# A decoder step whose sample states are read before their decay, with the prompt's state, memory keys and sums of squares rearranged

## The chip, the cores and the metric

One core of a Trainium2 chip runs the whole program; the other seven are idle. The metric is the device time of one execution in microseconds (us). PE is TensorE, ACT ScalarE, DVE VectorE, POOL GpSimd, SP SyncE. Everything is float32 but the routing's gather.

## The reference

One layer of a hybrid decoder runs over two groups of tokens with the same weights: 256 prompt tokens and 8 sample tokens with states of their own (264 columns in all). Three mixers work in parallel: a gated linear recurrence, retention with four heads, and attention on 256 memory tokens. Then comes a mixture of 32 experts. What the change touches, cut short:

```python
mkv = rmsnorm(mem_prompt, norm_mem[layer]) @ w_mem_kv[layer]     # memory keys and values, also outputs
...
def step(s, inp):                                                # retention; a sample has one step, c = 1
    qc, kc, vc = inp
    att = jnp.einsum('bhnk,bhmk->bhnm', qc, kc) * dmask
    o = (jnp.einsum('bhnm,bhmv->bhnv', att, vc)
         + jnp.einsum('bhnk,bhkv->bhnv', qc * q_decay[..., None], s))
    s = s * s_decay[:, None, None] + jnp.einsum('bhmk,bhmv->bhkv', kc * k_decay[..., None], vc)
    return s, o
...
o = o * lax.rsqrt(jnp.mean(o * o, axis=-1, keepdims=True) + EPS)
```

For a sample and a head, with decay γ, the new state is S' = γS + k vᵀ and the output is qᵀS', which is also γ qᵀS + (q·k) v. A state is 256 x 512 for each of 8 samples and 4 heads, 16 MB in all, and is read, updated and written back. The prompt's state is Kᵀ (decayed) times V, 256 x 512 for each head, and is only an output.

## The kernel before, in words

Activations lie feature by feature on the 128 partitions, eight tiles of 128 features (KT) by 264 tokens. A weight chunk is 1024 x 256 (1 MB, 2048 columns of a partition); SP loads 76 of them in order through a ring of five (`slot` tiles 0 to 4, L710), each when the last task that used its place has been evacuated. `project` (L912, L921) makes 128 output features of a chunk in 8 products for 264 columns, each two instructions on PE.

The mixer's order of work is one list, `tensor_order()` (L248 on), written out by hand. PE, ACT and DVE each run through this list and do their part of each task, in the order of the list, and wait by semaphores. So an engine can't pass a task of its own that waits. `weave(main, side)` spreads the side tasks evenly among the main ones. Tasks of the kinds of PROJECTIONS use PSUM banks 0 to 3 in turn, the others 4 to 6, the running sums `sc` and `so` bank 7.

The start: `mem_sq` squares the memory tokens on ACT and sums them over partitions with a matrix of ones on PE (`column_sums`, L931, 8 products); ACT takes the root, DVE the reciprocal (L1530), and DVE scales `memT` (L1532). Then `mk` and `mv` (L962) make keys and values in rows of tokens, and `mkT` (L985) transposes the keys. `x_sq` (L931 too) does the same for the tokens' norm.

The sample states in retention: a half state s (0 to 15) is a sample and two of its heads, 1 MB, in one of three buffers `st`. POOL runs a loop of its own beside the list (L841 to L854): `load_state` (L825) brings a half state, `v_broadcast` brings the value row to one partition with a small DMA (L831), waits for it and copies it to all partitions (L835), and L850 stores the updated half state. In turn s it waits for the update of s, stores s, broadcasts for s+2 and then loads s+2, once the store of s-1 has landed. Task `sd` is the decay on ACT (L1248 as every activation, two of 128x1024) and the update on DVE (L1685, four of 128x512). Task `so` reads the updated state on PE (L1117): four products of 512 columns with q in 8 columns of `QM`, which write the partitions of head h from 32h on, so the two heads of a half state have column groups of their own. `soT` (L1125) transposes the sum back.

The prompt in retention: `att` (L1083, L1086; masked on DVE, L1675) and `o` (L1096, L1097; evacuated by ACT) per head, and `S` (L1105), two products of 512 columns for each of eight blocks of the prompt's state, which ACT copies to `S_st` and stores itself (L1384). The gates `ga` and `gc` are evacuated by ACT, `lru_out` and `mem_out` by DVE. These tasks, `ret` and `so` are woven together in the stage from 321.5 to 519 us; the head of it reads `ga0 sd0 o00 sd1 ga1 o01 so0 ga2 o02 sd2 ga3 o03 so1`.

After the branches come `gb` with the norm of the retention output (`oq` squares on ACT, `on` sums four tiles on PE, L931), the swish gate `g`, the output products, and the last norm. Then the routing (`router_products`, L604 to L629; the masks on DVE, L1759 to L1804; the exact token rows in three bfloat16 parts by ACT and POOL, L874, L880) and the gather of the first four experts' tokens (L646). SP preloads three experts of six 1 MB tiles (L735) in tiles 0 to 17 as soon as the mixer has left them, and after that each part of expert e when expert e-3 has used its place (L742). PE's expert products are L662 and L672.

## Time and profile before

| what | us |
|---|---|
| median of 3 runs | 1208.26 |
| lowest, highest | 1199.17, 1208.51 |
| the profiled execution | 1210.12 |
| its span in the profile | 1208.3 |
| PE, DVE, ACT, POOL busy in the span | 990.0, 361.8, 226.5, 100.8 |
| DMA | 343.8 MB, 285 GB/s over the span |
| chain that ended last | PE 56%, SP's queue 21%, DMA 10%, DVE 7% |

The page has one profiled execution; times within it are counted from the start of its span. A busy share is an average over stages which are bound by different things, so the rows below are read by stage. PEclk is the clock that was granted to PE: 1.00 is 2.4 GHz, 0.50 is 1.2 GHz. An idle time in brackets is that of the engine just before the group, with what ended it. A wait of several semaphores is put down to the one that came last. In a timeline a matmul's time runs to its modelled end; in the chain it runs to the start of the next piece.

### The profile page before, as it was taken

The page shows a single profiled execution, that of the slowest core. Times are in us where ns is not written, and L with a number is a line of the kernel's source. Part 1 is how long each engine was busy: PE and PEld are TensorE (multiplying, and loading weights), DVE is VectorE, ACT ScalarE, POOL GpSimd, SP SyncE. Part 2 cuts the span into 40 slices and gives each one's busy share as a digit, 9 for nine tenths or more (in the row PEclk, how much of TensorE's full clock was granted, in tenths as well). Part 3 has the DMA queues.
Part 4 walks back from the last instruction along what each step waited for, and adds up shares of the span by engine and source line. Part 5 has one row for each costly group of instructions (what it writes and reads, how often), then busy time and mean ns, then how long its engine had stood idle before and what let it go on. Part 6 is the DMA issues. An engine that isn't in the chain of part 4 may idle for free.

```text
span 1208.3 us, 16392 instructions
## 1 busy us (share of the span) xinstructions
PE 990.0 (82%) x7006; PEld 723.0 (60%) x7006; DVE 361.8 (30%) x660; ACT 226.5 (19%) x465; POOL 100.8 (8%) x122
## 2 busy tenths in 40 slices
PE   6999999999996999999999947766667666666764
PEld 5888888778764775688888825433333333333333
DVE  1201583376223333423211163211135111111113
ACT  2111213204412222243100041101010101010102
POOL 0001121000123232200000041000000000000000
PEclk9999999999998999999999978999997989988788
DMA  9764557494667989833534964999999999999992
GB/s 289 244 234 158 175 180 273 162 292 115 216 204 248 300 246 304 285 122 124 192 123 139 382 278 184 417 417 416 416 417 417 416 417 416 417 416 417 417 415 81
DMA packets 138826, 343.80 MB, mean 285 GB/s; under 512 B 7640, under 2 KB 91864, under 8 KB 122360
## 3 DMA queue, kind: packets, MB, share of 16 engines
q1 hardware_dynamic: 123136, 287.94, 63.4%
q0 software_dynamic: 14464, 52.68, 12.8%
q10 hardware_dynamic: 1152, 2.10, 0.5%
q8 instruction: 58, 0.95, 0.3%
q14 instruction: 16, 0.13, 0.0%
HBM read 320.46 MB, written 22.20 MB: 284 GB/s over the span
## 4 chain that ended last, share of the span: by engine, by line
PE 56%; SPq 21%; DMA 10%; DVE 7%; issue 3%; ACT 2%; POOL 1%; DVEq 0%; ACTq 0%; POOLq 0%
PE psum L912 34%; SPq L742 21%; DMA arena<-in_w_up 8%; PE psum L962 5%; PE psum L662 3%; PE psum L921 2%; PE psum L1117 2%; DMA arena<-arena 2%; PE psum L672 2%; PE psum L931 1%; PE psum L646 1%; ACT arena L1248 1%; PE psum L1105 1%; DVE arena L1584 1%; DMA arena<-in_state_ret 1%
## 5 line engine op out<-in xcount | busy, mean ns | idle before, releaser
L912 PE MATMUL psum<-arena 128*128 128x264 f32 x2048 | 475.7, 389 | 0.0
L912 PEld LDWEIGHTS psum<-arena 128*128 128x128 f32 x2048 | 388.3, 191 | 82.2 <-issue 18.6
L662 PE MATMUL psum<-arena 128*32 128x256 f32 x2048 | 146.0, 435 | 114.7 <-DMA arena<-in_w_up 114.0
L662 PEld LDWEIGHTS psum<-arena 128*32 128x32 f32 x2048 | 78.4, 122 | 175.1 <-issue 151.2
L1248 ACT ACTIVATE arena<-psum 128x264 f32<-128x264 f32 (+5 forms) x180 | 75.7, 434 | 358.6 <-PE psum L912 251.9
L1248 ACT ACTIVATE arena<-arena 128x1024 f32<-128x1024 f32 (+7 forms) x67 | 58.7, 903 | 165.1 <-DVE arena L1725 84.8
L1685 DVE SCALAR_TENSOR_TENSOR arena<-arena 128x512 f32<-128x512 f32 x64 | 52.9, 888 | 116.0 <-ACT arena L1248 100.0
L1871 DVE SCALAR_TENSOR_TENSOR arena<-arena,psum 128x128 f32<-128x128 f32 x32 | 9.2, 289 | 231.3 <-ACT arena L1460 231.3
L672 PE MATMUL psum<-arena 128*32 128x256 f32 x1024 | 66.7, 405 | 11.7 <-ACT arena L1472 11.7
L1176 PE MATMUL psum<-arena 128*128 128x264 f32 x112 | 41.9, 458 | 24.3 <-DVE arena L1883 24.3
L962 PE MATMUL psum<-arena 128*128 128x256 f32 x256 | 56.3, 380 | 3.1 <-DVE arena L1532 3.1
L672 PEld LDWEIGHTS psum<-arena 128*32 128x32 f32 x1024 | 31.4, 115 | 41.7 <-ACT arena L1472 22.2
L962 PEld LDWEIGHTS psum<-arena 128*128 128x128 f32 x256 | 48.3, 190 | 9.7 <-issue 3.4
L1460 ACT ACTIVATE arena<-psum 128x128 f32<-128x128 f32 x32 | 8.9, 277 | 234.2 <-PE psum L662 234.2
L646 PEld LDWEIGHTS psum<-arena 128*128 128x128 bf16 x576 | 38.1, 108 | 18.0 <-issue 18.0
L646 PE MATMUL psum<-arena 128*128 128x128 bf16 x576 | 43.1, 239 | 2.0 <-DVE arena L1819 2.0
L1176 PEld LDWEIGHTS psum<-arena 128*128 128x128 f32 x112 | 18.0, 203 | 39.4 <-DVE arena L1883 36.6
L1826 DVE COPY arena<-psum 32x256 f32<-32x256 f32 x32 | 13.5, 421 | 77.2 <-PE psum L672 77.2
L1883 DVE TENSOR_TENSOR arena<-arena,psum 128x264 f32<-128x264 f32 x56 | 24.0, 428 | 40.4 <-PE psum L1176 40.4
L835 POOL PARTITION_BROADCAST arena<-arena x16 | 23.6, 1475 | 118.1 <-DMA arena<-arena 118.1
L1117 PE MATMUL psum<-arena 128*8 128x512 f32 x128 | 30.2, 593 | 3.4 <-DVE arena L1685 3.4
L921 PE MATMUL psum<-arena 128*128 128x264 f32 x128 | 29.8, 386 | 0.0
(236 smaller groups left out, 701.1 us busy)
## 6 DMA issues: line engine op xcount, KB each, us to landing
arena<-in_w_gate SPq DMA_DIRECT2D x64, 1024.0 KB, 23.1
arena<-in_w_up SPq DMA_DIRECT2D x64, 1024.0 KB, 22.6
arena<-in_w_down SPq DMA_DIRECT2D x64, 1024.0 KB, 23.0
arena<-in_w_in SPq DMA_DIRECT2D x48, 1024.0 KB, 5.3
arena<-in_state_ret POOLq DMA_DIRECT2D x16, 1024.0 KB, 6.7
out_ret_s<-arena POOLq DMA_DIRECT2D x16, 1024.0 KB, 8.5
arena<-in_w_mem_kv SPq DMA_DIRECT2D x8, 1024.0 KB, 9.6
arena<-in_cache_mem_k POOLq DMA_DIRECT2D x8, 1024.0 KB, 5.9
```

The costliest lines, as they stand in the source:

```text
L646: mm = pe.matmul(psum[:, 5 + k // 4, (k % 4) * P:(k % 4 + 1) * P], xr[x][:, t, k * P:(k + 1) * P], Sb[:, t, :], start=t == 0 and x == 0, s ...
L662: mm = pe.matmul(psum[32 * a:32 * a + SLOTS, bank, 0:256], tokens[:, 4 * half + k, SLOTS * j:SLOTS * (j + 1)], w[:, :, k, P * a:P * (a + 1 ...
L672: mm = pe.matmul(psum[32 * a:32 * a + SLOTS, bank, 0:256], hidden[:, SLOTS * (2 * half + f):SLOTS * (2 * half + f + 1)], w[:, f, 256 * a:2 ...
L742: sp.dma_start(into(s, i), expert_part(e, i)).then_inc(chunk_loaded[s], 16)
L912: mm = pe.matmul(ps(task)[:, 0:T], w[:, k, (i % 2) * P:(i % 2 + 1) * P], rhs[:, k, :], start=k == 0, stop=k == KT - 1 and not two)
L921: mm = pe.matmul(ps(task)[:, 0:T], w[:, k, (i % 2) * P:(i % 2 + 1) * P], rhs[:, KT + k, :], start=False, stop=k == KT - 1)
L962: mm = pe.matmul(ps(task)[:, 0:256], memT[:, k, m * P:(m + 1) * P], w[:, k, :], start=k == 0, stop=k == KT - 1)
L1117: mm = pe.matmul(psum[32 * h:32 * h + NS, 7, :], QM[:, 2 * h + i, b, :], st[:, s % 3, 2 * h2 + i, :], start=b == 0 and i == 0, stop=b == N ...
L1176: pe.matmul(psum[:, 7, 0:T], yS[:, (q - 1) % 2, d * P:(d + 1) * P], SwT[:, (q - 1) % 2, :], start=True, stop=True).then_inc(scatter_full, 1)
L1248: steps.did(nc.scalar.activation(out, in_, func, **kw), sem)
L1685: did(V.scalar_tensor_tensor(x, vb[:, s % 2, h2 * DV:(h2 + 1) * DV], kT[:, 2 * (2 * hp + h2) + i, TP + b:TP + b + 1], x, ALU.mult, ALU.add ...
L1883: V.tensor_tensor(x_res[:, d, :], x_res[:, d, :], psum[:, 7, 0:T], ALU.add).then_inc(scatter_added, 1)
```

## The change

1. *Sample states read undecayed.* `so` now waits for the load of the half state, not for its update. ACT's decay waits until `so` has read. The order in the list becomes read s+1, then decay and update s. The decay factor goes into a constant matrix `place`, by which `soT` gathers the parts, and (q·k) v is added (`qk`, `pqk`, `qkb`, `vqk`). `QM` gets 16 columns for each of a half state's four 128-row tiles, and each tile writes its own group of 32 partitions. POOL's row copies (`v_row`) are issued two turns ahead with two places; the loop around them is not in the diff and stays as it is.
2. *The prompt's state in the routing gap.* The `S` tasks leave the list. `prompt_state` makes the eight blocks between the transposes of `router_products`, ACT copies them into the place of `v_rows`, and SP stores them. `v_rows` and `k_rows` move to weight tiles 15 to 17, so the last three tiles of expert 2 are loaded after these stores. Experts 0, 1, 2 have tiles 6 to 11, 0 to 5, 12 to 17 now.
3. *Memory products on rows not normed.* DVE scales the memory tokens by the channel weights only (`memS`); keys are made transposed at once, and DVE multiplies them by the norm while it evacuates them; the values get it from a column (`mrow`) on ACT. `mkT` is gone, and the output of the keys is transposed on the host. SP loads the first weights between the halves of the memory tokens.
4. *Squares pre-added.* DVE adds the tiles of squares (`add_squares`), and PE sums one tile instead of eight or four.

With `att` h+1 ahead of `o` of h, in two buffers. The new list of the stage begins `ga0 so0 att1 so1 ga1 o00 sd0 ga2 so2 ga3 o01 sd1 ga4 so3 ga5 o02 sd2 ga6 o03 so4 ga7 sd3 lru_out0 att2 so5 lru_out1 sd4`, and ends `mem_out3 sd13 mem_out4 o32 so15 mem_out5 sd14 mem_out6 o33 sd15 mem_out7`.

```diff
-    ret = []
+    ret = [("att", 0)]
     for h in heads:
-        ret += [("att", h)] + [("o", h, j) for j in range(4)] + [("S", h, i) for i in range(2)]
-
-    so = [("sd", 0)]
+        ret += ([("att", h + 1)] if h + 1 < HEADS else []) + [("o", h, j) for j in range(4)]
+
+    so = [("so", 0)]
     for s in range(2 * NS):
-        so += ([("sd", s + 1)] if s + 1 < 2 * NS else []) + [("so", s)]
+        so += ([("so", s + 1)] if s + 1 < 2 * NS else []) + [("sd", s)]
...
-        [("mem_sq",)] + t("mk", 8)[:2] + [("xq",)] + t("mk", 8)[2:4] + [("x_sq",), ("lam",)] + t("mk", 8)[4:]
-        + weave(t("mv", 8), t("mkT", 4)) + t("mq", 8) + t("mqs", 2)
+        t("mk", 8)[:2] + [("mem_sq",), ("xq",)] + t("mk", 8)[2:4] + [("mrow",)] + t("mk", 8)[4:6]
+        + [("x_sq",), ("lam",)] + t("mk", 8)[6:] + t("mv", 8) + t("mq", 8) + t("mqs", 2)
...
+        def prompt_state(pe, n):
+
+            h, i = divmod(n, 2)
+            if n == 0:
+                read(pe, ("kr", 1, 1))
+                read(pe, ("vr", 1, 3))
+            if n >= 4:
+                pe.wait_ge(state_kept, n - 3)
+            for m in range(2):
+                mm = pe.matmul(psum[:, 4 + n % 4, :], k_rows[:, m, (2 * h + i) * P:(2 * h + i + 1) * P],
+                               v_rows[:, m, h * DV:(h + 1) * DV], start=m == 0, stop=m == 1)
+            mm.then_inc(state_full, 1)
...
+                for s in {3: (0, 1), 4: (2, 3), 5: (4, 5, 6, 7)}.get(u, ()):
+                    prompt_state(pe, s)
...
+            sp.dma_start(chan, dram["chan"]).then_inc(chan_in, 16)
             for h in range(2):
                 sp.dma_start(memT[:, 4 * h:4 * h + 4], dram["memT"].rearrange("(k p) n -> p k n", p=P)[:, 4 * h:4 * h + 4]).then_inc(mem_in[h], 16)
+                if h == 0:
+                    sp.dma_start(slot[:, 0, :].rearrange("p (k n) -> p k n", k=KT), chunks[0]).then_inc(
+                        chunk_loaded[0], 16)
...
+            for e, i in [(0, i) for i in range(6)] + [(1, 5), (2, 0), (2, 1), (2, 2)] + [(1, i) for i in range(5)]:
...
+            for n in range(2 * HEADS):
+                h, i = divmod(n, 2)
+                sp.wait_ge(state_kept, n + 1)
+                sp.dma_start(outs["ret_p"][h, i * P:(i + 1) * P, :], kept_state(h, i)).then_inc(s_out, 16)
+            sp.wait_ge(s_out, 16 * 2 * HEADS)
+            for i in range(3, PARTS):
+                s = tile_at(2, i)
+                sp.dma_start(into(s, i), expert_part(2, i)).then_inc(chunk_loaded[s], 16)
...
+            def v_row(s):
+
+                b, hp = n_state(s)
+                if s >= 2:
+                    pool.wait_ge(v_bcast, s - 1)
+                pool.dma_start(v_row0[:, s % 2, :], vs_rows[b:b + 1, hp * D:(hp + 1) * D]).then_inc(v_row_in[s % 2], 16)
+
             def v_broadcast(s):
...
+                pool.wait_ge(v_row_in[s % 2], 16 * (s // 2 + 1))
                 if s >= 2:
                     pool.wait_ge(st_updated, s - 1)
-                nc.gpsimd.partition_broadcast(vb[:, s % 2, :], v_row0[0:1, :], P).then_inc(v_bcast, 1)
+                nc.gpsimd.partition_broadcast(vb[:, s % 2, :], v_row0[:, s % 2, :], P).then_inc(v_bcast, 1)
+                if s + 2 < 2 * NS:
+                    v_row(s + 2)
...
-                for k in range(n):
...
+                pe.wait_ge(squares_added, n)
                 begin(task)
...
+                end(task, pe.matmul(ps(task)[:, 0:cols], ones, src[:, 0, 0:cols], start=True, stop=True))
...
-                    pe.wait_ge(st_updated, s + 1)
+                    pe.wait_ge(q_placed, 2)
+                    pe.wait_ge(st_in[s % 3], 16 * (s // 3 + 1))
+                    for g in range(4):
+
+                        mm = pe.matmul(psum[32 * g:32 * g + 2 * NS, 7, :], QM[:, 4 * hp + g, b, :], st[:, s % 3, g, :],
+                                       start=s == 0, stop=s == 2 * NS - 1)
+                    mm.then_inc(st_read, 1)
...
                     act.wait_ge(st_in[s % 3], 16 * (s // 3 + 1))
+                    act.wait_ge(st_read, s + 1)
...
+            def add_squares(x, n):
+
+                while n > 1:
+                    n //= 2
+                    v(V.tensor_tensor(x[:, 0:n, :], x[:, 0:n, :], x[:, n:2 * n, :], ALU.add),
+                      squares_added if n == 1 else None)
```

## Rows read from the trace of the kernel before

**Rows 1.** by stage: start and end, length, busy (x) by engine, PEclk, DMA, GB/s

```profile
0.00:76.50 76.50, 66.17 (x305) 57.70 (x306) 13.29 (x39) 16.98 (x29) 1.82 (x6) 1.00 0.76 241
...
321.50:519.00 197.50, 182.59 (x781) 127.56 (x780) 64.64 (x92) 47.88 (x73) 51.52 (x60) 0.97 0.78 262
...
696.00:738.30 42.30, 18.93 (x134) 12.05 (x132) 27.74 (x67) 14.08 (x25) 16.63 (x17) 0.68 0.46 187
...
738.30:1181.00 442.70, 288.82 (x3692) 164.55 (x3696) 90.47 (x235) 50.34 (x139) 0.00 (x0) 0.90 1.01 412
```

**Rows 2.** waits within 321.5 to 519: total us, times, longest

```profile
POOL arena L835 <- DMA arena<-arena: 118.1, 16, 9.7
...
DVE arena L1685 <- ACT arena L1248: 100.0, 13, 16.3
```

**Rows 3.** timeline of POOL: start, us, engine, line, what [idle before it, releaser]

```profile
401.14 1.30 POOL L835 PARTITION_BROADCAST arena<-arena  x1 [8.30 <-DMA arena<-arena]
...
402.27 0.81 POOL L825 DMA_DIRECT2D arena<-in_state_ret  x1
...
404.46 0.76 POOL L850 DMA_DIRECT2D out_ret_s<-arena  x1 [1.39 <-DVE arena L1685]
...
405.21 0.53 POOL L831 DMA_DIRECT2D arena<-arena  x1
...
410.88 1.31 POOL L835 PARTITION_BROADCAST arena<-arena  x1 [5.14 <-DMA arena<-arena]
```

**Rows 4.** chain that ended last, in order of time, around 400: start, us, what

```profile
395.54 3.56 PE psum L912 x16
...
399.11 0.43 PE psum L1096 x2
...
399.54 0.22 PE psum L1097 x2
...
399.76 1.82 PE psum L1117 x8
...
408.89 1.72 PE psum L1105 x4
```

**Rows 5.** timeline of PE, an expert's gate and up products

```profile
738.33 3.66 PE L662 MATMUL psum<-arena 128*32 128x256 f32 x64 [0.73 <-ACT arena L1442]
```

**Rows 6.** timelines of ACT and DVE: a copy of `o`, a decay, an update

```profile
389.35 0.38 ACT L1248 ACTIVATE arena<-psum 128x256 f32<-128x256 f32 x1 [1.86 <-PE psum L1097]
...
398.38 2.00 ACT L1248 ACTIVATE arena<-arena 128x1024 f32<-128x1024 f32 x2 [2.42 <-DMA arena<-in_state_ret]
...
434.82 2.74 DVE L1685 SCALAR_TENSOR_TENSOR arena<-arena 128x512 f32<-128x512 f32 x4 [7.31 <-ACT arena L1248]
```

**Rows 7.** line L825, the eleven loads of state from 380 to 519

```profile
DMA to landing us min/median/max: 5.7/6.6/9.0
```

**Rows 8.** windows across a stop of PE, and PE's line that ends it

```profile
376.00:382.00 6.00, 0.00 (x0) 0.00 (x0) 4.15 (x5) 1.99 (x3) 2.13 (x3) 0.52 0.24 61
...
382.00:386.20 4.20, 4.17 (x11) 3.38 (x12) 0.43 (x1) 1.10 (x2) 1.08 (x2) 0.50 0.97 389
...
382.03 1.22 PE L1096 MATMUL psum<-arena 128*128 128x256 f32 x2 [9.29 <-DVE arena L1675]
```

**Rows 9.** timeline of PE at the start: key and value products, queries

```profile
15.85 14.05 PE L962 MATMUL psum<-arena 128*128 128x256 f32 x64 [3.07 <-DVE arena L1532]
...
76.49 3.72 PE L912 MATMUL psum<-arena 128*128 128x264 f32 x16
```

**Rows 10.** timeline of PE, one sum of squares of the retention output

```profile
526.40 1.95 PE L931 MATMUL psum<-arena 128*128 128x264 f32 x8
```

**Rows 11.** timelines of PE and SP in the routing

```profile
720.89 1.02 PE L613 MATMUL psum<-arena 128*8 128x128 f32 x4 [7.27 <-ACT arena L1248]
...
731.66 5.56 PE L646 MATMUL psum<-arena 128*128 128x128 bf16 x72 [2.00 <-DVE arena L1819]
...
740.33 0.34 SPq L742 DMA_DIRECT2D arena<-in_w_gate  x1
```

More of the change, by code:

```diff
@@ L568, in states_stored @@
                 eng.wait_ge(st_out[i], 16 * len(range(i, 2 * NS, 3)))
-            for i in range(2):
-                eng.wait_ge(s_out[i], 16 * HEADS)
         def full(eng, task):
@@ L923, in project, with column_sums @@
                 end(task, mm)
-            def column_sums(task, src, n, cols, first=None):
+            def column_sums(task, src, cols, n):
+                pe.wait_ge(squares_added, n)
                 begin(task)
-                for k in range(n):
-                    if first is not None and k % 4 == 0:
-                        pe.wait_ge(squares, first + k // 4)
-                    mm = pe.matmul(ps(task)[:, 0:cols], ones, src[:, k, 0:cols], start=k == 0, stop=k == n - 1)
-                end(task, mm)
+                end(task, pe.matmul(ps(task)[:, 0:cols], ones, src[:, 0, 0:cols], start=True, stop=True))
             def residual_squares(k):
@@ L978, in _ @@
                         residual_squares(task[1] - 2)
-                elif kind == "mkT":
-                    q = task[1]
-                    read(pe, last["mk"])
-                    begin(task)
-                    for k in range(2):
-                        for m in range(2):
-                            mm = pe.transpose(ps(task)[:, (2 * k + m) * P:(2 * k + m + 1) * P],
-                                              mk_rows[:, m, (2 * q + k) * P:(2 * q + k + 1) * P], ident)
-                    end(task, mm)
                 elif kind == "mqs":
@@ L995, in _ @@
                     _, h, l = task
-                    read(pe, ("mkT", 3))
+                    read(pe, last["mk"])
                     read(pe, last["mq"])
@@ L1112, in _ @@
                         pe.wait_ge(bank7_zero, 2)
[L1113 to L1120 removed]
+                    pe.wait_ge(q_placed, 2)
[4 more added lines that the diff above has]
+                    mm.then_inc(st_read, 1)
+                elif kind == "qk":
+                    pe.wait_ge(qk_multiplied, 1)
+                    begin(task)
+                    for i in range(2):
+                        mm = pe.matmul(ps(task)[:, 0:HEADS * NS], ones, pqk[:, :, i, :], start=i == 0, stop=i == 1)
+                    end(task, mm)
                 elif kind == "soT":
@@ L1436, in _ @@
                     run(tmpB[:, 0:TT * 8], tmpB[:, 0:TT * 8], ACT.Exp, router_exp)
+                for h in {4: (0,), 5: (1,), 6: (2, 3)}.get(u, ()):
+                    act.wait_ge(state_full, 2 * h + 2)
+                    for i in range(2):
+                        run(kept_state(h, i), psum[:, 4 + (2 * h + i) % 4, :], ACT.Copy, state_kept)
             A = nc.scalar
```

236 lines of the change are left out of this document (135 added, 101 removed).

## The prediction

> **What bounds the kernel now.** I read first the table of busy time by stage, then the waits and the order of instructions inside the third stage, last the chain that ended last. The first 696 us are the token mixer, with TensorE busy almost throughout; in the 42.3 us of routing it is busy for 18.9; from 738.3 to 1181 us the expert weights stream at 412 GB/s and bound everything [rows 1]. The stream can't start before the mixer is through, so a microsecond won or lost in the mixer or the routing is one at the end. (Its 29 experts that are not preloaded are the same bytes before and after.)
>
> The change acts mostly in the stage from 321.5 to 519 us, in which sixteen half states of 1 MB go round three buffers while PE runs the gate and branch products. There TensorE is busy for 182.6 of 197.5 us, so it looks like a PE stage. But POOL waits 118.1 us in it for the small copy of a value row, and DVE 100.0 us for ACT's decay [rows 2]. POOL's own lines show one turn of this ring: broadcast at 401.14, load 402.27, store 404.46, row copy 405.21, next broadcast 410.88; turns take 10 to 13 us [rows 3]. Two loops of nearly equal length run here side by side: PE's work and the ring. Whoever lightens one must ask what the other does.
>
> **PE work in that stage.** One 264-column product of eight k-tiles (sixteen instructions) takes 3.56 us; an `o` 0.43 + 0.22 = 0.65; a state read `so` 1.82; one prompt-state product `S` 1.72 [rows 4]. The change takes the eight `S` out (13.8 us). The read goes from two column groups at a time to four: 512 columns by two passes are 0.86 (half of `S`'s 1.72, which has two products one after the other), plus some 0.1 for the weights: 0.95 each, 13.9 us less in sixteen. That four groups do run side by side, the experts show: 64 instructions of 256 columns take 3.66 us, 57 ns each [rows 5], about a quarter of the 0.215 us that one takes by itself (0.43 for the two passes of `o`) [rows 4]. So PE is relieved by 28 us, if nothing else holds it.
>
> **The ring after the change.** This is the step on which the forecast rests. Before, the order is decay s+1, read s: ACT and DVE work ahead of PE. The new order is read s+1, then decay s, each followed by one or two main tasks, since `weave` spreads 32 side tasks over 51 main ones. Now follow who waits for whom, with the program order of each queue. POOL issues the load of state s+2 only in its turn s, after the store of state s, and the store waits for update s. Update s waits for decay s, and ACT and DVE take tasks in program order: what stands ahead of decay s is the evacuation of the main tasks x that PE runs after read s+1. And PE, itself in order, stops at read s+2 until that load has landed. So all of it is in series, once for each state:
>
> read s+1, tasks x, evacuation of x, decay s, update s, store issue, broadcast and row issue, load s+2, read s+2.
>
> The three buffers don't help, because the load is issued after the update of the state two before it. The prices: read 0.95; product 3.56; `o` 0.65 where there is one; evacuation 0.5 (a copy of 0.38 and 0.1 to start); decay 2.00, and 0.15 until DVE starts [rows 6]; update 2.74, the row that overlaps no broadcast, as none does in the new order [rows 6]; 0.3 until POOL stores; then store issue to load issue: 0.76 for the store, 1.6 for the broadcast and its completion, 0.53 for the row copy [rows 3], 2.9 in all (that copy's 8 us are hidden now, being issued two turns ahead); load to landing 6.6 at the median, 5.7 to 9.0 [rows 7]; 0.1. Behind x that is 15.3 us where ACT evacuates last, and 13.2 where x is only a `lru_out`, which DVE takes while ACT decays early. Counting the twelve gaps from read 3 to read 15 in the new order: seven have a product and an `o` (0.95 + 3.56 + 0.65 + 15.3 = 20.5), three a gate alone (19.8), two a product that DVE evacuates (17.7 and, with the second DVE operation of `mem_out`, 18.2). Together 238.8 us, 19.9 a state, where PE has 9 us of work.
>
> Here a rule of the Trainium skill can be set beside the row. DMA: Bandwidth & Descriptors, section "Anatomy of one DMA — SWDGE (gpsimd) path", fits such a transfer as 2.0 us and its bytes by 436 GB/s, an estimate of 4.4 us for this megabyte. No load of this kind in the trace is as short as that; by the page the twelve gaps would be 26 us shorter.
>
> PE then stands idle some 10 us in each gap, and that costs a second time. In the one such stop of before (9.29 us), the granted clock went to half during the stop and stayed there for the 4.2 us after it, coming back with the work [rows 8]. 4.2 us at half clock are 2.1 us of work lost, and they fall on read and product x, inside the loop: 12 x 2.1 = 25.2. If the clock holds through such stops it is 0, the lower end for the range.
>
> Where the loop starts: reads 0 to 2 find their states loaded ahead. To the decay of state 1, PE has four products, three reads, one `att` (twice an `o`, 1.3) and two `o`: 19.7 us and by my estimate 0.8 of waits after 321.5, so 342.0; plus 15.3 is read 3 at 357.3. Read 15 comes at 357.3 + 238.8 + 25.2 = 621.3, and three more products, an `o` and one slow restart (14.4) end the stage at 635.7, against 519.0: **+116.7**. The retention norm follows with no new stop worth more than 1 us: the last store lands about when its first squares are due.
>
> **The start.** Before, PE sums eight tiles of squares, waits for the norm, and begins the keys at 15.85; the queries begin at 76.49 [rows 9]. Afterwards keys need only the scaled tokens and the first weights. I put that at 8 to 12 us: two megabytes ahead of the last tokens at 412 GB/s are 5, the rest is start, scaling and a slow clock. Sixteen products at 3.45 (14.05 for four, with the edges), one pair each for the two sums, and the little transpose, are 56.6; the sixteen key transposes are gone. The queries then begin at 65 to 69; I take 67: **-9.5** (-7 to -11). The adds that replace the sums are on DVE, idle here for all but 13.3 of 76.5 us [rows 1].
>
> **The norms of the retention output.** Each of the four sums has eight instructions [rows 10], 1.78 us at the sixteenth of 3.56 for one [rows 4]; two take 0.45: **-5.3**. The two adds on DVE hide behind the `gb` product between squares and sum. `qk`, `pqk` and `vqk` are some dozens of columns, under 1 us, and stand ahead of `ga` 0 beside PE's row transposes.
>
> **The routing gap.** It takes in eight `S` (13.8 us at full clock, 27.6 at half). PE has a hole of 7.27 us there [rows 11] and another as long before the ranks. The masks on DVE set the end; states 6 and 7 wait for ACT to empty the banks, so the last product ends near where the ranks start: 0 to +7, I take +1. Then the order of the preload: three tiles of expert 2 wait for all eight stores, the last of which can leave only after ACT's last copy, some 731, when the gather begins; about 4 us of landing (a quarter megabyte, less than a state's 5.7) and 7.6 us of weights (three of 1 MB at 412 GB/s) put the stream of expert 3 at 743 to 745 instead of 740.3 and the start of a transfer [rows 11], +3. Together **+4** (0 to +10). PE itself needs those tiles later.
>
> **Sum.** 116.7 - 9.5 - 5.3 + 4 = +105.9 on the profiled execution's 1210.1 (span 1208.3): 1316.0. The median of the runs is 1.9 lower, so **1314 us**, 8.8% slower.
>
> **Rivals.**
> *Serial, but cheaper (0.17).* The loop is as above, and the clock doesn't fall, or the loads are short: without the 27 us of slow restarts 1287; with loads at 5.7 as well (12 x 0.9) 1276; with short loads alone 1303. For it: POOL's loads meet fewer weight chunks when PE is slow. Against: the clock did fall at the one long stop [rows 8]. The Trainium skill's DMA: Bandwidth & Descriptors (the section above) would give 1288 by its 4.4 us, against the row.
> *Serial and dearer (0.08).* Each load stands behind the store issued 2.9 us before it in one queue; at the 9.0 of the slowest, 12 x 2.4 = 29 more: 1343 [rows 7].
> *The ring hides (0.05), the other side.* If the load of state s+2 didn't stand behind x, the loop would be read, decay, update, issue and load, 15.8 us for two states, 7.9 each, below PE's 9. PE would bound the stage: 32 x 3.56 + 16 x 0.65 + 3 x 1.3 + 16 x 0.95 = 143.4, an end at 464.9, and 1208.3 - 54.1 - 14.8 + 4 = 1143 (the run to run offset left out). It speaks for it that all four edits relieve PE, which seems to bind. It decides below about 13 us a state: at that, the stage gives back all of the other gains.
> *Nothing to measure (0.02):* a loop of just 13 us.
>
> **How the numbers follow.** The forecast itself has 0.68. Faster, by over 1% (about what a measurement of this kernel can tell): 0.05; within 1%: 0.02; slower: 0.93. The range takes in the three serial cases, 1276 to 1345.
>
> **What would show it.** Right: a stage from about 312 to 626 us (9.5 earlier), PE stops of some 10 us at every `so` from 3 on, waiting for the states' loads, about 22 us from read to read, POOL waiting for DVE's update and no more for the row copy; PEclk near 0.7 there; broadcast and update no longer overlapping, the update at 2.74; queries from 67 us; the first routed product within a few us of its place after the mixer. Wrong: reads every 9 to 12 us, or PE busy above 90% there. The sum is wrong in one term if a state takes 20 us (clock) or 25 (loads); wrong altogether if the loads turn out to be issued before the update of the state two before.

## The result, and the profile after

| | before | after |
|---|---|---|
| median of the runs, us (number) | 1206.78 (4) | 1315.6 (4) |
| lowest, highest | 1199.17, 1208.51 | 1315.4, 1316.22 |
| span of the profiled execution, us | 1208.3 | 1313.6 |

The ratio is 1.0903, with an interval of 1.0854 to 1.0953: the changed kernel is 9.0% slower. The forecast was 1314 us.

By stage the difference of the two spans, 105.3 us, falls so (the starts are those of the named instruction on PE in each trace):

| stretch | before | after | difference | forecast |
|---|---|---|---|---|
| start to the first query product | 76.49 | 67.69 | -8.8 | -9.5 |
| queries to the first `ga` | 245.11 | 245.60 | +0.5 | 0 |
| first `ga` to `soT` | 197.24 | 314.30 | **+117.1** | +116.7 |
| `soT` to the last six of the final sum of squares | 177.10 | 173.03 | -4.1 | -5.3 |
| from there to the end | 512.36 | 512.98 | +0.6 | +4 |

The same view by windows as [rows 1], of the kernel after (start and end, length, busy of PE, PEld, DVE, ACT, POOL, PEclk, DMA share, GB/s; PEld is TensorE's loading of weights, which overlaps PE):

```profile
0.00:67.70 67.70, 59.18 (x265) 51.77 (x266) 20.69 (x48) 12.39 (x17) 2.02 (x6) 1.00 0.87 273
...
313.30:627.60 314.30, 179.89 (x747) 128.47 (x746) 55.58 (x92) 43.24 (x65) 50.18 (x59) 0.76 0.44 153
627.60:799.00 171.40, 170.85 (x772) 145.74 (x771) 40.82 (x72) 28.31 (x47) 0.00 (x0) 1.00 0.55 193
799.00:845.00 46.00, 35.58 (x256) 20.44 (x254) 26.57 (x69) 18.49 (x34) 16.68 (x17) 0.96 0.57 224
845.00:1286.00 441.00, 287.66 (x3614) 162.79 (x3615) 89.29 (x233) 49.89 (x137) 0.00 (x0) 0.89 1.01 415
```

The third stage has lost some 28 us of work on PE and yet shows nearly the busy time of before, 179.9 against 182.6 [rows 1], in 314 us instead of 197: PE is idle for 134 us and runs at a mean clock of 0.76. No engine is near full: ACT, DVE and POOL are busy for 43 to 56 us each and the DMA engines for 44%. That is the picture of a chain of dependent steps, not of a bound engine.

Who waits for whom in that stage (total us, times, longest):

```profile
POOL out_ret_s L900 <- DVE arena L1773: 232.0, 15, 19.2
DVE arena L1773 <- ACT arena L1302: 140.4, 13, 20.4
...
PE psum L1165 <- DMA arena<-in_state_ret: 134.4, 13, 11.5
```

POOL's wait for the row copy [rows 2] is gone, as the change provides. In its place stands a circle: PE waits for the load, DVE for ACT's decay, POOL for DVE's update. One turn of it, from the timelines of PE, ACT, DVE and POOL (start, us, engine, line, [idle before, releaser]):

```profile
369.96 1.91 PE L1165 MATMUL psum<-arena 128*16 128x512 f32 x8 [10.45 <-DMA arena<-in_state_ret]
371.79 9.17 PE L962 MATMUL psum<-arena 128*128 128x264 f32 x32
...
377.73 3.88 ACT L1302 ACTIVATE arena<-arena 128x1024 f32<-128x1024 f32 x4
...
379.82 2.74 DVE L1773 SCALAR_TENSOR_TENSOR arena<-arena 128x512 f32<-128x512 f32 x4 [19.38 <-ACT arena L1302]
...
382.86 0.75 POOL L900 DMA_DIRECT2D out_ret_s<-arena  x1 [18.41 <-DVE arena L1773]
383.64 1.29 POOL L881 PARTITION_BROADCAST arena<-arena  x1
385.23 0.53 POOL L874 DMA_DIRECT2D arena<-arena  x1 [0.29 <-POOL arena L881]
385.77 0.79 POOL L867 DMA_DIRECT2D arena<-in_state_ret  x1
...
392.12 1.91 PE L1165 MATMUL psum<-arena 128*16 128x512 f32 x8 [9.85 <-DMA arena<-in_state_ret]
```

Read of state 4, product, ACT's copy and decay of state 3, update, store, broadcast, row copy, load of state 5 issued 15.8 us after the read began and landed some 6.3 us later: 22.16 us from read to read, and PE stops for 9.85 of them. (The four pieces of ACT at 377.73 are the decays of states 3 and 4: between them in the list stands nothing that ACT has to do, and state 4 has been read. So the turn that follows is the shorter one, 19.43 us.) The load's landing, as in [rows 7], after:

```profile
L867 POOL DMA_DIRECT2D arena<-in_state_ret x11: 790/790/799, 385.8 to 601.6; - x11
...
DMA to landing us min/median/max: 5.8/6.2/7.3
```

In the routing gap (compare [rows 11]), PE and SP after:

```profile
826.09 7.13 PE L622 MATMUL psum<-arena 128*128 128x512 f32 x16 [1.04 <-ACT arena L1302]
833.06 0.18 PE L655 MATMUL psum<-arena 128*128 128x32 bf16 x1
...
835.08 4.18 PE L678 MATMUL psum<-arena 128*128 128x128 bf16 x72 [1.64 <-DVE arena L1914]
...
840.37 3.66 PE L694 MATMUL psum<-arena 128*32 128x256 f32 x64 [0.73 <-ACT arena L1493]
...
826.06 8.64 SPq L773 DMA_DIRECT2D out_ret_p<-arena  x8
836.58 0.34 SPq L777 DMA_DIRECT2D arena<-in_w_up  x1
```

### The profile page after: what moved, and what is told of

Read it like the earlier page. It is cut to its first block, busy times and chain, and to the rows that moved or that the text cites. A ratio compares the mean times of both kernels' runs of the same rounds, so it can differ in the third digit from the quotient of the medians.

```text
span 1313.6 us, 16329 instructions
## 1 busy us (share of the span) xinstructions
PE 990.5 (75%) x6950; PEld 719.3 (55%) x6950; DVE 363.1 (28%) x681; ACT 221.5 (17%) x453; POOL 100.4 (8%) x122
## 4 chain that ended last, share of the span: by engine, by line
PE 42%; SPq 25%; issue 19%; DMA 5%; DVE 5%; POOL 3%; ACT 2%; DVEq 0%; POOLq 0%; ACTq 0%
PE psum L962 26%; SPq L784 25%; DMA arena<-in_w_up 3%; PE psum L1016 2%; PE psum L971 2%; PE psum L1028 2%; PE psum L694 2%; POOL arena L881 1%; PE psum L704 1%; ACT arena L1302 1%; DMA out_ret_s<-arena 1%; PE psum L678 1%; DVE arena L1665 1%; POOL arena L867 1%; POOL out_ret_s L900 1%
## 5 line engine op out<-in xcount | busy, mean ns | idle before, releaser
L962 PE MATMUL psum<-arena 128*128 128x264 f32 x2048 | 489.0, 397 | 0.0
L962 PEld LDWEIGHTS psum<-arena 128*128 128x128 f32 x2048 | 397.6, 196 | 95.7 <-issue 27.1
L694 PE MATMUL psum<-arena 128*32 128x256 f32 x2048 | 153.8, 453 | 114.4 <-DMA arena<-in_w_up 113.5
L1302 ACT ACTIVATE arena<-psum 128x264 f32<-128x264 f32 (+5 forms) x160 | 67.5, 439 | 495.0 <-PE psum L962 339.7
L1165 PE MATMUL psum<-arena 128*16 128x512 f32 x128 | 27.9, 960 | 134.4 <-DMA arena<-in_state_ret 134.4
L1773 DVE SCALAR_TENSOR_TENSOR arena<-arena 128x512 f32<-128x512 f32 x64 | 43.8, 747 | 140.5 <-ACT arena L1302 140.4
L1165 PEld LDWEIGHTS psum<-arena 128*16 128x16 f32 x128 | 2.7, 102 | 138.4 <-issue 138.3
L704 PE MATMUL psum<-arena 128*32 128x256 f32 x1024 | 63.7, 390 | 11.9 <-ACT arena L1523 11.7
L1230 PE MATMUL psum<-arena 128*128 128x264 f32 x112 | 40.6, 445 | 24.0 <-DVE arena L1978 24.0
L1230 PEld LDWEIGHTS psum<-arena 128*128 128x128 f32 x112 | 18.0, 202 | 38.5 <-DVE arena L1978 35.8
L1016 PE MATMUL psum<-arena 128*128 128x256 f32 x128 | 31.0, 404 | 8.5 <-DMA arena<-in_w_mem_kv 8.5
L1302 ACT ACTIVATE arena<-psum,arena 128x256 f32<-128x256 f32 (+2 forms) x49 | 22.8, 473 | 73.0 <-PE psum L1028 24.9
L1813 DVE SCALAR_TENSOR_TENSOR arena<-arena,psum 128x264 f32<-128x264 f32 x16 | 6.8, 427 | 96.8 <-PE psum L971 49.4
```

Source lines behind the costliest of these rows:

```text
L694: mm = pe.matmul(psum[32 * a:32 * a + SLOTS, bank, 0:256], tokens[:, 4 * half + k, SLOTS * j:SLOTS * (j + 1)], w[:, :, k, P * a:P * (a + 1 ...
L704: mm = pe.matmul(psum[32 * a:32 * a + SLOTS, bank, 0:256], hidden[:, SLOTS * (2 * half + f):SLOTS * (2 * half + f + 1)], w[:, f, 256 * a:2 ...
L962: mm = pe.matmul(ps(task)[:, 0:T], w[:, k, (i % 2) * P:(i % 2 + 1) * P], rhs[:, k, :], start=k == 0, stop=k == KT - 1 and not two)
L1016: mm = pe.matmul(ps(task)[:, 0:TP], w[:, k, (i % 2) * P:(i % 2 + 1) * P], memS[:, k, :], start=k == 0, stop=k == KT - 1)
L1165: mm = pe.matmul(psum[32 * g:32 * g + 2 * NS, 7, :], QM[:, 4 * hp + g, b, :], st[:, s % 3, g, :], start=s == 0, stop=s == 2 * NS - 1)
L1230: pe.matmul(psum[:, 7, 0:T], yS[:, (q - 1) % 2, d * P:(d + 1) * P], SwT[:, (q - 1) % 2, :], start=True, stop=True).then_inc(scatter_full, 1)
```

## The experiments

Two questions: is it the order of read and decay that makes the ring serial, and are its terms (the issue behind the update, the clock after a stop) of the size forecast? Then what the other parts of the change are worth. Three groups of kernels were timed together, e1 e2 e3 e5, then e3b e4 e6 e7, then e8 e9; each group has its own runs of the kernel before, with medians of 1201.8, 1204.84 and 1207.27 us. So small differences are read within a group.

### Read and decay of a state kept together (e1_pairs)

The changed kernel with read s directly ahead of decay s in the list; all else stays.

```diff
-    so = [("so", 0)]
-    for s in range(2 * NS):
-        so += ([("so", s + 1)] if s + 1 < 2 * NS else []) + [("sd", s)]
+    so = [(("so", s), ("sd", s)) for s in range(2 * NS)]
...
-        + weave(weave(branches, ret[1:]), so)
+        + [x for y in weave(weave(branches, ret[1:]), so) for x in (y if isinstance(y[0], tuple) else (y,))]
```

> The changed kernel with one edit: in the list of the stage the read of state s and its decay and update stand side by side, instead of the read of s+1 ahead of them with main tasks between. Theory (the load of s+2 stands in series behind the main tasks that ACT and DVE evacuate ahead of decay s): the series shrinks to read 0.95, decay 2.15, update 2.74 to 3.6, 0.3, store to load 2.9, load 6.2 to 8, 0.1, so 15.4 to 18 us for two states, 7.7 to 9 for one, about PE's 9.06 of work. From the first gate to the transposition of the sample outputs 150 to 165 us instead of 314.3, and 1150 to 1168 in all. PE stops at reads under 1 us each. Rival (the loads themselves, or POOL's queue, make PE wait wherever the read stands): the gap from read to read stays at 18 us or more, 1270 or more in all.

Measured: 1155.35 us (1154.3 to 1156.31), ratio to before 0.960 (0.957 to 0.963). The stage in windows, and its longest waits:

```profile
312.70:467.40 154.70, 151.10 (x746) 115.92 (x745) 56.93 (x92) 44.96 (x65) 50.58 (x59) 1.00 0.92 317
```
```profile
POOL out_ret_s L898 <- DVE arena L1771: 78.7, 15, 7.6
DVE arena L1771 <- ACT arena L1300: 69.4, 15, 6.9
```

314.3 us of stage become 154.7 with two lines of order. Nothing was taken away: same loads, same stores, same work. ACT reaches decay s as soon as read s is done, DVE follows, and the load of state s+2 leaves while PE works on the tasks behind the read, so PE waits at most 1.1 us at a read and the clock stays at 1.00. PE is now the bound (151.1 of 154.7). The loads are slower than in the changed kernel, 8.5 us at the median against 6.2, at 317 GB/s against 153, and that costs nothing. This kernel is faster than both: it has what the four edits save on PE, without the circle.

### The load issued ahead of the store (e2_load_early)

The changed kernel, POOL issuing load s+2 at the head of its turn s, not behind the wait for update s.

```diff
+                if s >= 1 and s + 2 < 2 * NS:
+                    load_state(s + 2)
...
-                    if s >= 1:
-                        load_state(s + 2)
```

> The changed kernel with its order of tasks kept, but POOL issues the load of state s+2 at the start of its turn s, ahead of the wait for update s; it then waits only for the store of s-1 to land. Theory (it is the load's place behind update s that puts all in series): read s+2 now hangs on update s-1, which follows read s by 4.2 to 5.2 of tasks, 0.5, 2.15 and 2.74; then 0.3, the store's landing 4.8 to 8, the load's 6.2, 0.1: 22 to 26 us for two states, 11 to 13 each instead of 21.7. The stage takes 314.3 less 12 times 8.7 to 10.7, so 186 to 210, and the whole 1187 to 1211. Rival (the loads themselves are slow or wait for PE): 1270 or more. Second rival (three buffers are enough, once the load is early, for PE to be the bound): 1150 to 1165.

Measured: 1196.41 us (1191.61 to 1199.28), ratio 0.9936 (0.9908 to 0.9964). From read 3 to read 15 the trace shows 150.9 us, 12.6 a state, where the changed kernel has 260.8. PE and POOL around one turn:

```profile
391.50 1.05 PE L1165 MATMUL psum<-arena 128*16 128x512 f32 x8 [2.24 <-DMA arena<-in_state_ret]
...
405.24 1.91 PE L1165 MATMUL psum<-arena 128*16 128x512 f32 x8 [4.71 <-DMA arena<-in_state_ret]
...
418.08 1.05 PE L1165 MATMUL psum<-arena 128*16 128x512 f32 x8
```
```profile
396.58 0.78 POOL L867 DMA_DIRECT2D arena<-in_state_ret  x1 [2.50 <-DMA out_ret_s<-arena]
403.01 0.77 POOL L902 DMA_DIRECT2D out_ret_s<-arena  x1 [5.64 <-DVE arena L1773]
```

So the place of the load in POOL's program is the link that closes the circle. Opened there, with the bad order of the list left as it is, 119 us come back. What is left of the stops (2.2 to 6.1 us, at seven of the thirteen reads) comes from the buffer: load s+2 can't start before store s-1 has landed, and that store still waits for a late update.

### Both together (e4_pairs_load_early)

The two edits above in one kernel.

> Both cures together: read and decay of a state side by side, and the load of s+2 ahead of the wait for update s. Theory (with the pairs alone PE is the bound, and only 3.6 us of stops are left at six reads): the stops go and nothing else, 1150 to 1154 against 1155.4 with the pairs alone. Rival (the early load collides with the stores and the weight chunks): 1155 or more.

Measured: 1167.55 us (1165.22 to 1171.26), ratio 0.9687 (0.9618 to 0.9756). The median is 12 us above that of the pairs alone, which were timed in another group; by the two profiles it is 10 us (span 1163.4 against 1153.2), and 9.6 of them lie in the stage, 164.3 us against 154.7. The rival was right. POOL in this kernel, and its wait in the stage:

```profile
344.08 0.78 POOL L865 DMA_DIRECT2D arena<-in_state_ret  x1 [8.20 <-DMA out_ret_s<-arena]
344.86 0.76 POOL L900 DMA_DIRECT2D out_ret_s<-arena  x1
...
354.30 0.78 POOL L865 DMA_DIRECT2D arena<-in_state_ret  x1 [6.07 <-DMA out_ret_s<-arena]
```
```profile
POOL arena L865 <- DMA out_ret_s<-arena: 83.5, 13, 8.2
```

POOL is in order too. With the load at the head of the turn it stands up to 8.2 us waiting for the store of state s-1 to land, and the store of state s, whose update was done at 338.6, stands behind it: the 344.86 follows at once, with no wait for DVE. It also lands later, having gone out right behind the load: 8.8 us at the median, where the pairs alone have 5.7 (the loads, 6.8 against 8.5, land sooner). So the collision is one with the store, and the next load waits for it. In these two orders, then, the store has to go first where the updates are early (e1 against e4), and the load where they are late (e2 against the changed kernel).

### TensorE kept at work before each read (e3_pe_kept_busy, e3b_no_stop)

The changed kernel with products repeated before each of the reads 3 to 15, into the same sums, which they leave as they are: 16 products (7.1 us) in the first, 22 (9.8 us) in the second. The serial loop stays; only what PE does in the stop differs.

```diff
+                again = 2 if (kind in ("lru_out", "gc", "mem_out") and i % 2 == 0 and task != ("mem_out", 6)
+                              or task in (("ga", 4), ("ga", 6))) else 0
+                for k in [k for _ in range(again) for k in range(KT)]:
+                    pe.matmul(ps(task)[:, 0:T], w[:, k, (i % 2) * P:(i % 2 + 1) * P], rhs[:, k, :],
+                              start=k == 0, stop=k == KT - 1)
```

> The changed kernel, in which the thirteen projections that stand last before a read (3 to 15) are computed three times over into the same bank, so PE works 7.1 us longer in each gap and stands idle only about 1 to 3 us instead of 10. The results are the same. Theory (each stop brings half clock, which costs the series 2.1 us a gap): reads come 19.6 us apart instead of 21.7, and the whole takes about 1290, although PE does 93 us more work. First rival (the clock has no share in the series): 1315, unchanged. Second rival (PE's work sets the stage): 1315 + 93 = 1408. If the clock falls even at the short stop that is left, between 1290 and 1315.

Measured: 1309.43 us (1305.25 to 1312.11), ratio 1.0887 (1.085 to 1.0924); the twelve gaps are 251.6 us, 9.2 less than in the changed kernel. Two reads of it:

```profile
370.18 1.05 PE L1170 MATMUL psum<-arena 128*16 128x512 f32 x8 [3.42 <-DMA arena<-in_state_ret]
...
389.40 1.91 PE L1170 MATMUL psum<-arena 128*16 128x512 f32 x8 [2.43 <-DMA arena<-in_state_ret]
```

At the stops that were left, 1.5 to 4.4 us, 8 of 13 reads came at half clock (1.91 us instead of 1.05), four at full clock and one in part (1.28), and their length doesn't sort them: the 3.42 here kept the clock, the 2.43 lost it. So it took away only a part of what it was to take away. Hence the second one:

> As the kernel with PE kept busy, but with 22 products of filling (9.8 us) instead of 16 (7.1) ahead of reads 3 to 15, since the clock still fell at 8 of the 13 stops of 1.5 to 4.4 us that were left. Theory (a stop costs the series 2.1 us through the clock): no stop over 1 us is left, all reads run at full clock, 1.05 us each in the profile, and the twelve gaps from read 3 to 15 sum to 238 to 243 us instead of 260.8. The whole is 1292 to 1300, with 127 us more work on PE. Rival (the gaps that were shorter before were so by chance of the DMA): about 1309 as before it, or above 1315 if the filling delays reads.

Measured: 1292.19 us (1288.58 to 1295.49), ratio 1.0719 (1.0644 to 1.0793). Its window from read 3 to read 15, and then that of the changed kernel:

```profile
347.90:584.40 236.50, 228.86 (x1080) 185.69 (x1084) 41.42 (x68) 31.60 (x47) 39.03 (x46) 1.00 0.47 160
```
```profile
348.30:609.10 260.80, 137.28 (x552) 96.54 (x556) 41.10 (x68) 31.97 (x48) 39.03 (x46) 0.74 0.42 145
```

PE has 118 us more of nominal work in it (twelve fillings of 9.8; the thirteenth stands before read 3, 127 in the kernel), and the loop is 24.3 us shorter, 2.0 a state. Stops of up to 1.5 us are left, and all reads take 1.05 us. The loads land in 6.2 us at the median, as in the changed kernel, so it isn't they that gained. The clock after the stops was a cost of its own, of the size forecast (25.2), and the rest of the loop, 236 us, is the chain. The median is 23.4 us lower.

### The prompt's state products nearly empty (e7_gap_empty)

The changed kernel with 8 of 512 columns in each of the sixteen products of `prompt_state`, so that most of the prompt's state is not computed. Copies and stores stay as they are.

```diff
-                mm = pe.matmul(psum[:, 4 + n % 4, :], k_rows[:, m, (2 * h + i) * P:(2 * h + i + 1) * P],
-                               v_rows[:, m, h * DV:(h + 1) * DV], start=m == 0, stop=m == 1)
+                mm = pe.matmul(psum[:, 4 + n % 4, 0:8], k_rows[:, m, (2 * h + i) * P:(2 * h + i + 1) * P],
+                               v_rows[:, m, h * DV:h * DV + 8], start=m == 0, stop=m == 1)
```

> The changed kernel, whose products of the prompt's state in the routing gap make 8 columns instead of 512; the copies and stores stay, so the prompt's state that it returns is mostly not computed. PE has 14 us less work there. Theory (those products hold PE's clock up through the gap, and that is why the gap came out 0.6 us longer instead of 4): the clock falls to half, the gather of the first experts takes 5.5 us instead of 4.2, the first expert product comes 1 to 3 us later, and the whole takes 1317 to 1319. Rival (they cost the gap what they take): 1310 to 1314. If neither: 1315 to 1316.

Measured: 1315.43 us (1312.9 to 1316.95), ratio 1.0901; not told apart from the changed kernel. The middle of the gap, and the gather behind it:

```profile
810.00:835.00 25.00, 12.72 (x82) 10.39 (x81) 18.66 (x52) 14.58 (x28) 13.54 (x12) 0.60 0.40 151
```
```profile
833.89 6.62 PE L678 MATMUL psum<-arena 128*128 128x128 bf16 x72 [1.96 <-issue]
...
841.62 3.66 PE L694 MATMUL psum<-arena 128*32 128x256 f32 x64 [0.73 <-ACT arena L1493]
```

With the full products the same window of the changed kernel has PEclk 1.00 and 19.09 us of PE busy, and the gather takes 4.18 us. It takes 4.18 in all six profiled kernels that have the full products there, and 5.56 to 6.94 in the five without `prompt_state` and 6.62 in this one. From the last sum of squares (800.62, here 799.78) the first expert product comes after 39.75 us with the products and 41.84 without; the end of the span comes 512.98 and 513.1 after it. In the gap the products hold the ranks up by 0.7 us (32.44 us after that sum, 31.73 without) and the start of the gather by 0.35, and give 2.4 back in its clock; the weight stream behind them doesn't turn the 2.1 us that remain into time. The slower gather is there, the longer whole isn't, and the rival by which the products cost the whole what they take has nothing for it.

### Parts 3 and 4 of the change alone (e6_before_memory_squares)

The kernel before with the memory products on rows not normed and the squares pre-added (the hunks of the diff for these two parts, the largest of which is `take_mem_keys` with `mrow` and `add_squares`), and nothing of the states.

```diff
-                    for k in range(KT):
-                        did(V.scalar_tensor_tensor(memT[:, k, :], memT[:, k, :], cv("norm_mem", k), rstd[:, 0, 0:TP],
-                                                   ALU.mult, ALU.mult), mem_normed)
...
+            def take_mem_keys(i):
+
+                full(dve, ("mk", i))
+                v(V.tensor_tensor(mkT[:, i, :], ps(("mk", i))[:, 0:TP], rstd[:, 0, 0:TP], ALU.mult), free_of(("mk", i)))
```

> The kernel before with two parts of the change alone: memory products on rows not normed, and squares pre-added. The states, the prompt's state and the routing are as before. By the forecast's terms -9.5 and -5.3, by the trace of the changed kernel -8.8 and -4.1. So 12.9 us less than the kernel before, a ratio of 0.989, if what PE saves in stages that it bounds arrives at the end in full. Rival (the ring of states and the expert stream take it back): 0 to 5 us less.

Measured: 1185.86 us (1182.15 to 1189.23), ratio 0.9818 (0.9749 to 0.9887), 19 us less and not 13. In its trace the queries start at 68.05 and the first `ga` at 313.11, 8.4 and 8.5 earlier, where the forecast had 9.5 and the trace of the changed kernel 8.8. But the stage, in which nothing is changed, is 189.1 us long instead of 197.2:

```profile
313.11 3.73 PE L917 MATMUL psum<-arena 128*128 128x264 f32 x16
...
502.17 0.60 PE L1137 MATMUL psum<-arena 128*128 128x128 f32 x4
```

Of the 21.0 us by which its span is shorter (1187.3), 8.5 lie ahead of the stage, 8.2 in it and 5.3 in the norms behind it; the end is 1.0 longer. The 8.2 are what is over the 13 expected. That points to a length of the stage that isn't fixed in the kernel before, and to two more runs.

### The value rows ahead, and the kernel before once more (e5, e9, e8)

The kernel before with the row copies issued two turns ahead (part 1's edit on POOL, with the old order of decay, update, read), profiled twice, and the kernel before unchanged, profiled a second time.

```diff
-                pool.dma_start(v_row0[0:1, :], vs_rows[b:b + 1, hp * D:(hp + 1) * D]).then_inc(v_row_in, 16)
-                pool.wait_ge(v_row_in, 16 * (s + 1))
...
+                pool.wait_ge(v_row_in[s % 2], 16 * (s // 2 + 1))
...
+                if s + 2 < 2 * NS:
+                    v_row(s + 2)
```

> The kernel before with one part of the change alone: the row copies of POOL issued two turns ahead into two places. Everything else is as before. Theory (two loops of nearly equal length: POOL's turn of 12 us, with 8 us for the copy in it, and PE's work): the turn falls to 8 us and PE is the bound; its stops (some 15 us of the stage) and slow clock after them go, so the stage takes 175 to 185 instead of 197.5, and the whole 1185 to 1196. Rival (PE, busy for 92% of it, was the bound already): 1203 to 1208.

Measured: 1201.07 us (1193.37 to 1202.08), ratio 0.9972 (0.9947 to 0.9997), its span 1194.6. A miss by the runs: they say -3, the profile -14.

> The kernel before, unchanged, profiled a second time. Its executions spread over 10 us (1199 to 1209), and its first profile (span 1208.3, stage from the first gate to the transposed sum 197.2 us) is one of the long ones. If the spread comes from the ring of states, an execution near 1200 has a stage of 188 to 191 us with the rest of the program within 1 us of the first profile, and POOL's wait for the row copy is shorter by about as much in a state (118 us down to about 110 or less). If the spread lies elsewhere (the expert stream), the stage is 196 to 198 us again and the time from the mixer's end on is what is shorter.

Measured: 1202.25 us (1199.27 to 1211.62), ratio to the kernel before 0.9963 (0.9924 to 1.0003), its span 1207.7. The profiled execution is again a long one, so the question about one near 1200 stays unanswered.

> The kernel before with the value rows issued two turns ahead, as in the changed kernel, profiled a second time; the order of decay and read is that of before. Theory: the row copy isn't on the path any more, a turn of the ring then waits for DVE's update and through it for the tasks of PE, so the stage is 183 to 189 us whatever the execution, span 1194 to 1201. Rival: the ring finds another wait (the load or the store's landing) and this kernel spreads over 10 us as before does, with a stage of 190 us or more in an execution of 1200 or longer.

Measured: 1202.04 us (1195.94 to 1202.31), ratio 0.9939 (0.9879 to 0.9998), its span 1200.3. The stage in windows with POOL's wait in it, first of the kernel before in its second profile, then of e9:

```profile
324.20:516.80 192.60, 182.96 (x779) 127.40 (x778) 63.46 (x92) 47.99 (x73) 51.43 (x60) 0.97 0.80 268
```
```profile
POOL arena L835 <- DMA arena<-arena: 112.2, 16, 9.2
```
```profile
324.30:507.80 183.50, 179.66 (x778) 125.29 (x778) 57.39 (x92) 48.23 (x73) 51.18 (x59) 0.99 0.81 281
```
```profile
POOL out_ret_s L856 <- DVE arena L1691: 96.3, 14, 10.3
```

The stage of before was 197.2 us in its first profile and is 192.6 in this one, and 189.1 in e6, which has the same ring. With the rows ahead it was 183.3 and 183.5, with PE busy for 98% of it. So the row copy did hold the ring of before, by 6 to 14 us in these traces; POOL's wait for it was 118.1 us in all, then 112.2, then gone.

The runs don't show that gain clear of their noise. The ratios say 3 and 7 us, with intervals that end at 0.9997 and 0.9998; but beside e8, which is the kernel before in the same group (1202.25), e9 is 0.2 us lower. Other parts of the program vary by as much. The first query product comes at 76.49 and 76.55 us in the profiles of before and e5, and at 79.13 and 79.10 in those of e8 and e9, where the first sums and keys take 2.6 us longer (PEclk 0.94 from 7 to 34 us, where the first profile has 1.00); from the last sum of squares to the end it is 512.3 us in e5 and 515.4 in e9. These two account for the 5.7 us by which e9's span is longer than e5's, with the same stage, and e8's stage, 4.6 us shorter than the first, is mostly used up in the same way.

Both profiles of before have spans of 1208, while its timed runs lie between 1199 and 1216; how long the stage is in a run near 1200 stays open. For the changed kernel it doesn't matter: there the row copy is off the path, and 13 us of it more or less are not in the sum.

## Why the prediction was right

**The ring (+116.7, measured +117.1).** The mechanism stood as told: POOL issues the load behind the update, the update stands behind the evacuation of the tasks that follow read s+1, and PE stops at read s+2. The experiments break the circle at two places, in the order of the list (e1, the stage 160 us shorter) and in POOL's program (e2, the twelve gaps 110 us shorter), and it is gone both times. Its terms:

| term | forecast | measured |
|---|---|---|
| first `ga` to read 3 | 35.8 | 35.0 |
| twelve gaps, with the clock | 264.0 | 260.8 |
| of it the clock | 25.2 | 24.3 (with e3b) |
| of it the chain | 238.8 | 236.4 |
| store issue to load issue | 2.9 | 2.9 (382.86 to 385.77) |
| load to landing | 6.6 | 6.2 |
| read 15 to the end | 14.4 | 18.5 |

**The last row is a mistake that others hid.** I took three products, an `o` and one slow restart, and set the sum against "519.0" of before. That figure is behind `soT`, which has a fourth product ahead of it (`gb` 0, 3.56 us). The end of the stage was 4.1 us later than I had it, and the gaps and the way to read 3 were 3.2 and 0.8 us shorter. That this term came within 0.4 us is an accident of three errors; its parts were right to 1 or 2%, but for the last.

**Loads.** With less traffic in the stage (153 GB/s against 262 [rows 1]) they landed in 6.2 us at the median instead of 6.6 [rows 7], and in 7.3 at worst. Twelve times 0.4 us is 4.8, more than the 3.2 by which the gaps came out shorter. That each load stands behind a store issued 2.9 us before doesn't show: the store lands in 4.8 us (median), before in 8.5. The dearer rival (1343) has nothing in the trace. The Trainium skill's DMA: Bandwidth & Descriptors, section "Anatomy of one DMA — SWDGE (gpsimd) path", would have 4.4 us by estimate; the trace does not agree, for the shortest of eleven took 5.8.

**The clock.** It was taken from a single stop of before [rows 8]. In the changed kernel every read behind a stop (8.6 to 11.5 us, thirteen of them) took 1.91 us, and e3b puts 24.3 us on it for the twelve gaps. The rival without this term had 1287, and e3b, whose loop is without it, has a median of 1292.

**The start (-9.5, measured -8.8).** The keys begin at 8.52:

```profile
8.52 9.66 PE L1016 MATMUL psum<-arena 128*128 128x256 f32 x32 [8.52 <-DMA arena<-in_w_mem_kv]
```

That is 1.9 earlier than the 10.4 that 67 less 56.6 comes to, and from there to the queries it is 59.2 and not 56.6. The first 32 instructions took 9.5 us (to 18.02), where half of the 64 in [rows 9] are 7.0, and that is the 2.6. I had named the slow start, but put it into the beginning and not into the work.

**The retention norms (-5.3, measured -4.1).** The sums did shrink to a product each. Two small things were left out: PE stops once for DVE's adds at the first of them (0.55 us), and `soT` takes 0.81 where it took 0.44 (eight instructions instead of four), 0.9 of the 1.2 us together. In e6, which has the old `soT` and no such stop, the same edit gives the 5.3 in full (171.76 us where the kernel before has 177.10).

**The routing gap (+4, measured +0.6).** The term that was mis-sized most, against its size, and in both its parts. The first (+1) took the sixteen products as something that could only push. They end at 833.06, where the ranks start, and hold these up by 0.7 us (e7). What I did not see is that they keep the clock up: the gather, 5.56 us behind its two stops in [rows 11], takes 4.18. Over the five profiles of the old form the way from the last sum to the first expert product is 42.4 to 43.9 us, 42.8 in the mean; over the six with `prompt_state` in full, 39.75 to 41.9, 40.9 in the mean: -1.9.

The second part (+3) is not there. The stores of the prompt's state after:

```profile
L773 SPq DMA_DIRECT2D out_ret_p<-arena x8: 332/332/348, 826.1 to 834.4; - x8
...
DMA to landing us min/median/max: 2.0/2.1/2.2
```

They land in 2.1 us where I had about 4, and the last left 1.3 us earlier than I had it. So the late tiles of expert 2 were issued 36.0 us after the last sum (836.58), where the forecast's own figures put them at 39.1. With their 7.6 us of weights that is 43.6, while the kernel before issued expert 3 at 44.4 (740.33). From the last sum to the end of the span it is 512.3 to 515.4 us in the five profiles (513.5 in the mean) and 512.9 to 513.6 in the six (513.3): no difference. What the first expert product gains is lost behind it, as in e7.

**What was held for the other side (1143).** The pairs came to 1155: a stage of 154.7 us, where I had 143.4 for a stage bound by PE. The idea of that rival was sound for another order of the list. The order as written excluded it, and reading that order was worth more than all the prices.

## What to carry to other kernels

Write down, for one turn of a ring, who waits for whom, through every queue that runs in program order: engines that walk a common list, and the one that issues the transfers. If the load of buffer s+2 is issued behind the use of buffer s, and that use stands in the list behind the wait for buffer s+1, then the three buffers hide nothing of the load: PE stopped 8.6 to 11.5 us at each of thirteen reads here. This change relieves the engine at work and cost 9%, and the same change with its two dependent tasks side by side is 4% faster than before: the order is to be looked at before the operations.

## What the runs showed of the hardware that I had not expected

- Behind stops of TensorE of 1.5 to 4.4 us the read came at half clock at 8 of 13 places, at full clock at four and in between at one (1.28 us), and length doesn't sort them: 2.43 us lost the clock and 4.01 kept it (e3). Filling the stops of the changed kernel with useless products, all but 1.5 us at most, made the loop 24.3 us shorter, while PE did some 118 us more of nominal work in it (e3b).
- Sixteen products of 512 columns (32 instructions) spread over the routing held the granted clock at 1.00 from 810 to 835 us, where it was 0.60 without them (e7). Before, it was 0.60 in the same place of its own trace (710 to 731.6), and the gather behind it took 5.56.
- POOL's stores of a state landed in 4.6/4.8/7.8 us (least, median, most) with the stage at 153 GB/s, and in 5.1/8.5/10.8 before, at 262 GB/s; the loads moved much less, 6.2 against 6.6. At 317 GB/s (e1) the loads took 8.5.
- The changed kernel's runs lie within 0.8 us, those of the pairs within 2.0, those of the kernel before within 9 to 16 in every group of runs. The stage with the row copy in its ring is one part of it (197.2, 192.6 and 189.1 us with the same work). The rows ahead, with a stage of 183.3 and 183.5, still vary by 6 to 9; in their two profiles the difference lies at the start (2.55 us, at a PEclk of 0.94 in the one of e9) and behind the last sum of squares (3.1 us). What decides between them stays open.
